# The Fourier branch's input in a two-mixer encoder layer: 128-position chunks transposed with the position transform's matrix in place of the identity, and the shift added to the transform's column of frequency zero

## Chip, cores, metric

One Trainium2 chip, 8 cores, one launch. The metric is the device time of the slowest core in microseconds (us). Each core runs the same program on three sequences' worth of 2048 positions: its own prompt sequence and half of a longer workload (cores 0 to 3: one sample sequence of 4096; cores 4 to 7: two more prompt sequences). The cores exchange nothing.

## What is computed

```python
mod = jax.nn.silu(c) @ w_ada + b_ada
shift, scale, gate = jnp.split(mod, 3, axis=-1)
h = rmsnorm(x, norm_g) * (1.0 + scale[:, None, :]) + shift[:, None, :]
z = h @ w_in                                            # (B, S, IN_WIDTH)
a, ga, u, v, gb, ma, mb = jnp.split(z, IN_SPLITS, axis=-1)
y_a = fourier_branch(a, w_fmix, b_fmix) * jax.nn.silu(ga)   # fft2 over (positions, 128 group channels), real part
y_b = sgu_branch(u, v, ...) * jax.nn.silu(gb)
merged = jax.nn.sigmoid(ma) * (y_a @ w_pa) + jax.nn.sigmoid(mb) * (y_b @ w_pb)
out = x + gate[:, None, :] * (merged @ w_out)               # then a final rmsnorm
```

D_MODEL is 1024, the Fourier branch is 512 wide. The change touches only how `a`, transformed over 128 positions, is made.

## The kernel before

Every engine's program is an order written out by hand: `S.op`, `S.pe` and `S.dma` append to the engine's stream and put in the semaphore waits that the named regions ask for. So each engine does its own work strictly in the order of the calls.

**The A stage** makes the Fourier input. It runs twice: as `A` (block 1: 16 chunks of 128 positions, the own prompt sequence) near the start, and as `A2` (block 0: 32 chunks) in the middle, between tile T = 3 and tile T = 4 of the main loop. Both handle groups of four chunks, `body()`, with q counting groups and j the chunk in a group. Per chunk: a load of 128x1024 fp32 (`load_to`, a ring of 8 slots in A, 6 in A2), a sum of squares on ScalarE (`sq`, L421, two chunks a call), two tiny operations on GpSimd for 1/rms (L408, L410), a scaling into bf16 on VectorE (`sc`, L427). Per group: `fe` transposes the four scaled chunks on TensorE with the identity (32 transposes of 128x128, L462, into 4 banks of bf16, two 512-column halves a bank) and moves each of the 8 halves to the tile hT with the adaLN factor and shift (4 on VectorE L475, 4 on ScalarE L480). Per chunk again: `a_proj` projects with 8 matmuls of 512 columns (L505), VectorE moves the result to bf16 (L313), `stage1` multiplies by the position transform's matrix F (one matmul of 512 columns, L515), the result is moved to bf16 (L311 on ScalarE or L313 on VectorE in turn) and written to DRAM (`Gd`, L518). `stage1` of a chunk is kept in `pend` and issued after the next chunk's `a_proj`; `flush` issues the last one.

PSUM has 8 banks, `ps0` to `ps7`. `newbank()` hands them out in turn to whatever is issued next, so a matmul group must wait until the bank that was handed out eight calls earlier has been emptied:

```python
    def newbank():
        b = bank_ctr[0] % 8
        bank_ctr[0] += 1
        return b
```

While a group is projected, the next one is made ready (`fe(q + 1)`), and the one after that is scaled (`sc`) and squared (`sq`). In A2 two `out_chunk`s of tile T = 3 come before the body and one after q = 0 and after q = 1 (`hooks`): 16 matmuls L621, two additions on VectorE L631, a square on ScalarE L657, later a scaling L663 on VectorE (`finish`).

**After a block.** `s3_begin` reads all of `Gd` back (L538) once its last write has landed; `s3_single`/`s3_joint` (L575; L550, L560) do the second step of the transform from there. Block 1 is followed by the V section of two tiles (L734, then L747 on ScalarE empties its four banks), then projections L724 and the tables of `late_tabs` (the last is b_s, read by L383). Block 0 is followed by tile T = 4: V section, two L724 groups, then L550. The first L804 comes when the second step is through. The rest, to the end of the kernel, is the main loop, one tile of 512 positions after another. The w_in sections for later are loaded by GpSimd's queue from hooks of block 1 (`hooks1`).

Of the kernel before, what the change touches and what calls it, by code (L numbers as in the profile page):

```python
# [170 lines left out]
def _consts(kind):  # L171
# [11 lines left out]
    c["E0"], c["E1"] = bf(_joint(kind)), bf(_single())  # L183
    return c
# [26 lines left out]
def build_nc():  # L211
# [30 lines left out]
    E1 = din("E1", [128, 16 * 128 + 64], BF16)  # L242
    gate_d = nc.dram_tensor("gate_d", [3, D], F32)
# [16 lines left out]
    id3_sb = sb("id3_sb", [3, 3], F32)  # L260
    bfm_sb = sb("bfm_sb", [128, 4], F32)
# [93 lines left out]
    tab(F_sb, Fm.ap())  # L355
    S.dma("sp", tabs[:1], "s_tab", writes=["tabs"])
# [136 lines left out]
    def a_ev(k):  # L493
        return O_SGA + 1024 * (k % 2)

    def g_ev(f, k):
        ring = [O_SIG + 1024 * i for i in range(4)] + [O_SGA + 2048, O_SGA + 3072]
        if f:
            ring += [O_MG + 1024 * i for i in range(6)]
        return ring[k % len(ring)]  # L500

    def a_proj(hoff, j, f, m, N1):
# [40 lines left out]
    def s3_joint(blk, goff, eoff):  # L543
# [14 lines left out]
        if blk == 0:  # L558
# [4 lines left out]
            for u in range(2):  # L563
                dst = Zv[:, u, :, :, :, 64:66].rearrange("p g r s e -> p (g r s) e")
                src = ps[b][:].rearrange("p (g u a e) -> p u g a e", g=4, u=2, e=2)[:, u]
                evict(dst.rearrange("p (g a) e -> p g a e", g=4), src, [("ps", b)], [("z", g, u) for g in range(4)], eng="dve")

    def s3_single(blk, goff, eoff):
# [12 lines left out]
        if blk == 0:  # L581
# [6 lines left out]
            evict(dst, src, [("ps", b)], [("z", g, 1) for g in range(4)])  # L588

# [263 lines left out]
    class ABlock:  # L853
# [3 lines left out]
        def __init__(self, f, nq, ring, N1, src, dst, xoffs, extra=()):  # L857
# [6 lines left out]
            self.pend = []  # L864
# [484 lines left out]
```

How the kernel before makes its waits and increments, by code:

```python
        def run(stream, e):  # L1227
            for it in stream:
                if it[0] == "wait":
                    e.wait_ge(sems[it[1]], it[2])
                elif it[0] == "raw":
                    it[1](e)
                else:
                    ins = it[1](e)
                    ins.then_inc(sems[it[2]], it[3])
```

## Time and profile before

| | |
|---|---|
| median of 3 timed runs | 1238.93 us (1237.38 to 1239.28) |
| profiled execution, span of the slowest core (core 3) | 1238.0 us |
| spans of the other cores | 1229.1 to 1236.5 us |
| TensorE matmul busy, share of the span | 97% |
| VectorE, ScalarE, GpSimd busy | 58%, 38%, 25% |
| A stage, block 1 (core 3) | PE at 49.6 to 99.1 us |
| A stage, block 0 (core 3) | PE at 443.5 to 537.3 us |

The profiled execution's time is its span, 1238.0 us, from the first to the last instruction of the slowest core; the timed runs' median lies 0.9 us above it. A row of the trace reads: start, duration, engine, line of the kernel, operation, output<-input, shapes, count, and in brackets the idle time of the engine just before and what ended it. Matmuls overlap, so a matmul's own duration is longer than its place in the row; the place is read from one start to the next.

### The profile page before, as it was taken

Reading aid. Unit: us, or ns where it says so; the run is one execution under the profiler, and the core shown is the slowest. Engines: PE = TensorE matmul, PEld = TensorE weight load, DVE = VectorE, ACT = ScalarE, POOL = GpSimd, SP = SyncE. Lnnn points to the kernel's source line nnn. Section 1 sums busy time; section 2 is a strip of 40 time slices with the busy share of each in tenths; the row PEclk is TensorE's granted clock in tenths of the full one; section 3 lists DMA queues with packets and bytes.
Section 4 is the critical chain, followed back from the end, with each engine's and each line's share of the span. In section 5 each row is a group of like instructions: output and inputs, shape, how many; then the busy total and the mean of one; then the engine's idle time right before and its main releaser. Section 6 shows DMA issues by size and latency. Waiting matters only on the chain.

```text
span 1238.0 us, 19716 instructions; the slowest of 8 cores (1229.1 to 1238.0 us)
## 1 busy us (share of the span) xinstructions
PE 1197.1 (97%) x6128; PEld 563.9 (46%) x6128; DVE 717.9 (58%) x1147; ACT 475.3 (38%) x820; POOL 303.5 (25%) x393
## 2 busy tenths in 40 slices
PE   5799999999999999999999999999999999999997
PEld 1354544444444455545444444444444444444443
DVE  0384495565666678848756446545567554455544
ACT  1484332323324377845333243234243333332322
POOL 0131122611121232201712212212217113122111
PEclk9899999999999999999999999999999999999999
DMA  9999896234564388657322502513254315033121
GB/s 283 275 242 173 200 168 168 78 107 150 151 173 153 102 275 272 224 158 163 83 88 69 137 35 77 129 51 103 86 123 116 120 68 137 36 98 105 52 85 69
DMA packets 91267, 166.59 MB, mean 135 GB/s; under 512 B 39834, under 2 KB 52506, under 8 KB 90014
## 3 DMA queue, kind: packets, MB, share of 16 engines
q1 hardware_dynamic: 80750, 138.98, 36.7%
q0 software_dynamic: 9120, 17.96, 9.6%
q10 hardware_dynamic: 1296, 8.40, 2.0%
q8 instruction: 52, 0.85, 0.3%
q14 instruction: 49, 0.40, 0.1%
HBM read 143.41 MB, written 31.47 MB: 141 GB/s over the span
## 4 chain that ended last, share of the span: by engine, by line
PE 85%; DMA 6%; DVE 4%; SPq 2%; issue 2%; POOL 1%; ACTq 0%; ACT 0%; DVEq 0%; POOLq 0%
PE ps L724 41%; PE ps L621 13%; PE ps L844 7%; PE ps L838 7%; PE ps L505 6%; PE ps L734 5%; DMA arena<-w_ada 3%; PE ps L462 2%; DMA arena<-xA 1%; DMA Gd<-arena 1%; DVE arena L815 1%; DVE arena L820 1%; SPq L538 1%; PE ps L804 1%; SPq L338 1%
## 5 line engine op out<-in xcount | busy, mean ns | idle before, releaser
L724 PE MATMUL ps<-arena 128*128 128x512 bf16 x2688 | 601.8, 379 | 0.5 <-ACT arena L747 0.3
L724 PEld LDWEIGHTS ps<-arena 128*128 128x128 bf16 x2688 | 262.1, 98 | 312.8 <-issue 3.6
L830 ACT ACTIVATE arena<-ps 128x512 bf16<-128x512 f32 x192 | 112.2, 596 | 243.7 <-PE ps L724 201.0
L849 POOL TENSOR_TENSOR arena<-arena 128x512 bf16<-128x512 bf16 x84 | 117.1, 1394 | 274.7 <-DVE arena L847 272.3
L621 PE MATMUL ps<-arena 128*128 128x512 bf16 x768 | 171.1, 379 | 0.0
L841 DVE TENSOR_TENSOR arena<-ps,arena 128x512 bf16<-128x512 f32 x96 | 66.1, 689 | 167.5 <-PE ps L838 165.5
L657 ACT ACTIVATE arena<-arena 128x1024 bf16<-128x1024 f32 x47 | 49.7, 1058 | 212.2 <-DVE arena L631 212.1
L408 POOL TENSOR_TENSOR stat<-stat,eps_sb 128x1 f32<-128x1 f32 (+1 forms) x113 | 30.7, 272 | 392.1 <-ACT arena L657 287.9
L421 ACT ACTIVATE arena<-arena 128x1024 bf16<-128x1024 f32 x96 | 101.5, 1057 | 62.9 <-DMA arena<-xB 43.0
L621 PEld LDWEIGHTS ps<-arena 128*128 128x128 bf16 x768 | 75.1, 98 | 90.3 <-issue 0.6
L427 DVE TENSOR_SCALAR arena<-arena,stat 128x1024 bf16<-128x1024 f32 x96 | 82.4, 885 | 50.7 <-POOL stat L410 50.3
L313 DVE CAST arena<-ps 128x512 bf16<-128x512 f32 (+2 forms) x150 | 81.3, 583 | 48.2 <-ACT arena L311 19.3
L838 PE MATMUL ps<-arena 128*128 128x512 bf16 x384 | 98.5, 379 | 4.2 <-DVE arena L820 2.5
L631 DVE TENSOR_TENSOR arena<-ps,arena 128x512 f32<-128x512 f32 x96 | 64.6, 687 | 61.9 <-PE ps L621 59.4
L844 PE MATMUL ps<-arena 128*128 128x512 bf16 x384 | 98.5, 379 | 0.5 <-DVE arena L793 0.5
L505 PE MATMUL ps<-arena 128*128 128x512 bf16 x384 | 93.9, 390 | 4.3 <-DMA arena<-w_in 4.3
L734 PE MATMUL ps<-arena 128*128 128x512 bf16 x384 | 84.8, 379 | 0.0
L754 ACT ACTIVATE arena<-ps 128x512 bf16<-128x512 f32 x96 | 54.4, 601 | 64.4 <-PE ps L724 60.2
L410 POOL TENSOR_TENSOR stat<-stat,mh_sb 128x1 f32<-128x1 f32 (+1 forms) x113 | 71.3, 631 | 16.9 <-POOL stat L408 1.3
L847 DVE TENSOR_TENSOR arena<-ps,arena 128x512 bf16<-128x512 f32 x96 | 66.1, 689 | 13.7 <-PE ps L844 9.6
L747 ACT ACTIVATE arena<-ps,bnag 128x512 bf16<-128x512 f32 x48 | 33.5, 779 | 89.8 <-DVE bnag L743 89.8
L311 ACT ACTIVATE arena<-ps 128x352 bf16<-128x352 f32 (+3 forms) x103 | 44.3, 489 | 48.5 <-PE ps L515 15.4
(82 smaller groups left out, 929.3 us busy)
## 6 DMA issues: line engine op xcount, KB each, us to landing
arena<-xB SPq DMA_DIRECT2D x96, 512.0 KB, 4.7
arena<-xA SPq DMA_DIRECT2D x48, 512.0 KB, 6.5
yu<-arena SPq DMA_DIRECT2D x47, 512.0 KB, 2.8
arena<-w_ada SPq DMA_DIRECT2D x24, 512.0 KB, 5.7
arena<-w_in POOLq DMA_DIRECT2D x9, 1024.0 KB, 16.8
arena<-w_ada ACTq DMA_DIRECT2D x8, 1024.0 KB, 23.2
Gd<-arena SPq DMA_DIRECT2D x48, 128.0 KB, 5.0
arena<-Gd SPq DMA_DIRECT2D x12, 512.0 KB, 9.6
```

The source lines that it names most:

```text
L313: S.op("dve", lambda e: e.tensor_copy(out=dst, in_=src), reads=reads, writes=writes)
L410: S.op("pool", lambda e: e.tensor_tensor(out=dst, in0=dst, in1=mh_sb[:, 0:n], op=ALU.pow), reads=wk + ["mh"], writes=wk)
L421: S.op("act", lambda e: e.activation(out=junk, in_=fv(XS[k], 1024), func=AF.Square, scale=0.03125, accum_out=stat[:, 0, si:si + 1]), reads ...
L427: S.op("dve", lambda e: e.tensor_scalar(out=xr, in0=fv(XS[k], 1024), scalar1=stat[:, 1, si:si + 1], scalar2=None, op0=ALU.mult), reads=gk( ...
L505: S.pe([lambda e, kc=kc: e.matmul(ps[b][:], lhsT=hT[:, kc, j * 128:(j + 1) * 128], rhs=w_in_sb[:, 0, kc, :], start=(kc == 0), stop=(kc == ...
L621: mm = [[lambda e, b=bs[half], dmc=dmc, half=half: e.matmul(ps[b][:], lhsT=tb.mg[:, dmc, j * 128:(j + 1) * 128], rhs=w_out_sb[:, dmc, half ...
L724: S.pe([lambda e, kc=kc: e.matmul(ps[b][:], lhsT=w_in_sb[:, sec, kc, col:col + 128], rhs=tb.hT[:, kc, :], start=(kc == 0), stop=(kc == 7)) ...
L734: S.pe([lambda e, kc=kc, b=b, j=j: e.matmul(ps[b][:], lhsT=tb.hT[:, kc, j * 128:(j + 1) * 128], rhs=w_in_sb[:, SEC["V"], kc, :], start=(kc ...
L830: S.op("act", lambda e, b=b, so=so: e.activation(out=bv(so, 512), in_=ps[b][:], func=AF.Sigmoid), reads=[("ps", b)], writes=gk(so, 1024))
L838: S.pe([lambda e, k=k: e.matmul(ps[b][:], lhsT=w_pa_sb[:, k, dmc * 128:(dmc + 1) * 128], rhs=tb.sga[:, k, :], start=(k == 0), stop=(k == 3 ...
L844: S.pe([lambda e, k=k: e.matmul(ps[b2][:], lhsT=w_pb_sb[:, k, dmc * 128:(dmc + 1) * 128], rhs=tb.sgb[:, k, :], start=(k == 0), stop=(k == ...
L849: S.op("pool" if dmc < 7 else "dve", lambda e: e.tensor_tensor(out=tb.mg[:, dmc, :], in0=tb.mg[:, dmc, :], in1=bv(sl[1], 512), op=ALU.add) ...
```

## The change

The transpose of a chunk becomes a matmul with the chunk as the stationary operand and F as the moving one (`fa_t`): it transposes and applies the position transform at once. So `a_proj`'s result is already what `stage1` made, and is moved and written to `Gd` directly; `stage1`, its bank, its second eviction, `pend` and `flush` go. The 48 matmuls L515 are gone.

A plain matmul's output is fp32, so a group's tile takes one bank for each of its 8 column blocks kc (128 columns of x for the four chunks), not half a bank. `fa` moves them with the factor alone: kc 1, 4, 7 on ScalarE, the other five on VectorE. Inside a body `fe(q + 1)` comes in two halves of four kc, one before the projection of chunk j = 1 and one before that of j = 2; before, all of it came before j = 2. The last `fe` of a block (positions of a main tile) is the old one. The projection's eviction now alternates ScalarE (even chunks) and VectorE (odd ones).

The shift is constant over positions, so it only adds to frequency zero: `shift_rows` splits it into two bf16 parts, `shift_cols` projects it (32 matmuls of 6 columns, once, after group q = 0 of block 1), and `shift_add` adds it to one column of the second step's result. `kz` is a small table with the factors (one more 1.5 KB load).

```diff
+    kz = [4.0, 32.0 ** 0.5, 0.0] if kind == "S" else [4.0, 4.0, 4.0]
+    c["kz"] = np.tile(np.array(kz, dtype=np.float32), (128, 1))
...
+    tab(kz_sb[:], kz.ap())
     S.dma("sp", tabs[:1], "s_tab", writes=["tabs"])
...
-    def a_ev(k):
-        return O_SGA + 1024 * (k % 2)
+    def fa_t(xoff, kc):
+
+        xr = bv(xoff, 4096).rearrange("p (j d) -> p j d", j=4)
+        b = newbank()
+        S.pe([lambda e, j=j: e.matmul(ps[b][:, j * 128:(j + 1) * 128], lhsT=xr[:, j, kc * 128:(kc + 1) * 128],
+                                      rhs=F_sb, start=True, stop=True) for j in range(4)],
+             reads=gk(xoff, 8192) + ["tabs"], writes=[("ps", b)])
+        return b
+
+    def fa(xoff, off, slot, kcs, banks=()):
+
+        hT = hview(off)
+        for n, kc in enumerate(kcs):
+            b = banks[n] if n < len(banks) else fa_t(xoff, kc)
+            hk = gk(off + 1024 * kc, 1024)
+            if kc % 3 == 1:
+                S.op("act", lambda e, b=b, kc=kc: e.activation(out=hT[:, kc, :], in_=ps[b][:], func=AF.Copy,
+                                                               scale=Gtab[:, kc, slot:slot + 1]),
+                     reads=[("ps", b), "Gtab"], writes=hk)
+            else:
+                S.op("dve", lambda e, b=b, kc=kc: e.tensor_scalar(out=hT[:, kc, :], in0=ps[b][:], scalar1=Gtab[:, kc, slot:slot + 1],
+                                                                  scalar2=None, op0=ALU.mult),
+                     reads=[("ps", b), "Gtab"], writes=hk)
+
+    def shift_rows():
+
+        S.op("dve", lambda e: e.tensor_copy(out=shl[:, :, 0, :], in_=modT[:, 0:8, :]), reads=["modT"], writes=["shl"])
+        S.op("dve", lambda e: e.tensor_tensor(out=shl[:, :, 1, :], in0=modT[:, 0:8, :], in1=shl[:, :, 0, :], op=ALU.subtract),
+             reads=["modT", "shl"], writes=["shl"])
+
+    def shift_cols():
+
+        b = newbank()
+        S.pe([lambda e, g=g, kc=kc: e.matmul(ps[b][:, 6 * g:6 * g + 6], lhsT=w_in_sb[:, 0, kc, g * 128:(g + 1) * 128],
+                                             rhs=shl[:, kc].rearrange("p v u -> p (v u)"), start=(kc == 0), stop=(kc == 7))
+              for g in range(4) for kc in range(8)], reads=["shl"] + wink[0], writes=[("ps", b)])
+        pv = ps[b][:, 0:24].rearrange("p (g v u) -> p g v u", g=4, v=2)
+        S.op("dve", lambda e: e.tensor_copy(out=zs[:], in_=pv[:, :, 0, :]), reads=[("ps", b)], writes=["zs"])
+        S.op("dve", lambda e: e.tensor_tensor(out=zs[:], in0=pv[:, :, 1, :], in1=zs[:], op=ALU.add), reads=[("ps", b), "zs"], writes=["zs"])
+        S.op("dve", lambda e: e.tensor_tensor(out=zs[:], in0=zs[:], in1=kz_sb[:].unsqueeze(1).to_broadcast([128, 4, 3]), op=ALU.mult),
+             reads=["zs", "tabs"], writes=["zs"])
+
+    def shift_add(u, slot):
+
+        zk = [("z", g, u) for g in range(4)]
+        v = Zv[:, u, :, 0, 0, 0:1]
+        S.op("dve", lambda e: e.tensor_tensor(out=v, in0=v, in1=zs[:, :, slot:slot + 1], op=ALU.add), reads=zk + ["zs"], writes=zk)
 
     def g_ev(f, k):
-        ring = [O_SIG + 1024 * i for i in range(4)] + [O_SGA + 2048, O_SGA + 3072]
+        ring = [O_SIG + 1024 * i for i in range(4)] + [O_SGA + 1024 * i for i in range(4)]
         if f:
             ring += [O_MG + 1024 * i for i in range(6)]
         return ring[k % len(ring)]
...
-        ao, go = a_ev(n), g_ev(f, n)
-        evict(bv(ao, 512), ps[b][:], [("ps", b)], gk(ao, 1024), eng="dve")
-
-        def stage1():
-            b1 = newbank()
-            S.pe([lambda e: e.matmul(ps[b1][:], lhsT=F_sb, rhs=bv(ao, 512), start=True, stop=True)],
-                 reads=gk(ao, 1024) + ["tabs"], writes=[("ps", b1)])
-            evict(bv(go, 512), ps[b1][:], [("ps", b1)], gk(go, 1024), eng=("act", "dve")[n % 2])
-            S.dma("sp", [lambda e: e.dma_start(out=dram_ap(Gd[f], m * 512, [[N1 * 512, 128], [1, 512]]), in_=bv(go, 512))],
-                  "s_gw%d" % ((go - O_SIG) // 1024 % 16), reads=gk(go, 1024), writes=[("G", f, m)])
-
-        return stage1
+        go = g_ev(f, n)
+        evict(bv(go, 512), ps[b][:], [("ps", b)], gk(go, 1024), eng=("act", "dve")[n % 2])
+        S.dma("sp", [lambda e: e.dma_start(out=dram_ap(Gd[f], m * 512, [[N1 * 512, 128], [1, 512]]), in_=bv(go, 512))],
+              "s_gw%d" % ((go - O_SIG) // 1024 % 16), reads=gk(go, 1024), writes=[("G", f, m)])
 
     def rowsA(m):
         return xA.ap()[m * 128:(m + 1) * 128, :]
...
-        def fe(self, g):
-            fe2(self.dst[g][0], self.dst[g][1], self.xoffs[g % 2])
+        def fe(self, g, half=None):
+            if g < self.nq:
+                fa(self.xoffs[g % 2], self.dst[g][0], self.dst[g][1], range(8) if half is None else range(4 * half, 4 * half + 4))
+            elif half != 0:
+                fe2(self.dst[g][0], self.dst[g][1], self.xoffs[g % 2])
 
         def body(self, hooks):
 
             for q in range(self.nq):
                 for j in range(4):
-                    if j == 2:
-                        self.fe(q + 1)
-                    st1 = a_proj(self.dst[q][0], j, self.f, 4 * q + j, self.N1)
-                    if self.pend:
-                        self.pend.pop(0)()
-                    self.pend.append(st1)
+                    if j in (1, 2):
+                        self.fe(q + 1, j - 1)
+                    a_proj(self.dst[q][0], j, self.f, 4 * q + j, self.N1)
                     if j % 2 == 0:
                         self.sc(2 * q + j // 2 + 4)
                         self.sq(2 * q + j // 2 + 5)
                 if q in hooks:
                     hooks[q]()
 
-        def flush(self):
-            while self.pend:
-                self.pend.pop(0)()
-
...
     hooks1 = {
+        0: shift_cols,
         1: lambda: w_sec(1, after=[("aq", 1, 6)]),
...
-    fe0 = fe_t(A.xoffs[0])
+    fb0 = [fa_t(A.xoffs[0], kc) for kc in range(4)]
...
-    fe_e(fe0, hoffs[0], 0)
+    fa(A.xoffs[0], A.dst[0][0], A.dst[0][1], range(8), fb0)
+    shift_rows()
...
-    A.flush()
     s3_begin(1)
...
-        v_section(tb, (lambda: (A2.flush(), s3_begin(0))) if T == 4 else None)
+        v_section(tb, (lambda: s3_begin(0)) if T == 4 else None)
```

In `s3_joint` and `s3_single` a `shift_add` call follows the eviction of the extra columns (three calls in all).

In what follows, p0 to p3 are the projections of a group's four chunks, k0 to k7 the eight transposing steps of the next group.

TensorE in block 0, one group (q = 1) before: L505 is a projection, L515 `stage1`, L462 the transposes.

```order
L505 MATMUL ps2<-arena 128x512 x8
L515 MATMUL ps3<-arena 128x512
L505 MATMUL ps4<-arena 128x512 x8
L515 MATMUL ps5<-arena 128x512
L462 MATMUL ps6<-arena 128x128 x8
L462 MATMUL ps7<-arena 128x128 x8
L462 MATMUL ps0<-arena 128x128 x8
L462 MATMUL ps1<-arena 128x128 x8
L505 MATMUL ps2<-arena 128x512 x8
L515 MATMUL ps3<-arena 128x512
L505 MATMUL ps4<-arena 128x512 x8
L515 MATMUL ps5<-arena 128x512
```

The same engine in block 0, one group (q = 2) of the change: L557 is a projection, L504 a transposing step.

```order
L557 MATMUL ps6<-arena 128x512 x8
L504 MATMUL ps7<-arena 128x128 x4
L504 MATMUL ps0<-arena 128x128 x4
L504 MATMUL ps1<-arena 128x128 x4
L504 MATMUL ps2<-arena 128x128 x4
L557 MATMUL ps3<-arena 128x512 x8
L504 MATMUL ps4<-arena 128x128 x4
L504 MATMUL ps5<-arena 128x128 x4
L504 MATMUL ps6<-arena 128x128 x4
L504 MATMUL ps7<-arena 128x128 x4
L557 MATMUL ps0<-arena 128x512 x8
L557 MATMUL ps1<-arena 128x512 x8
```

Both groups take twelve banks. Before, p2 (third L505) takes ps2, which p0 had; now p2 (third L557) takes ps0, which k1 had, and k7 takes ps7, which k0 had.

ScalarE at the same places. Before (L421 squares, L311 an eviction after `stage1`, L480 evictions of hT):

```order
L421 ACTIVATE arena,stat<-arena 128x1024 x2
L311 ACTIVATE arena<-ps5 128x512
L480 ACTIVATE arena<-ps7,modT,Gtab 128x512 x2
L480 ACTIVATE arena<-ps1,modT,Gtab 128x512 x2
L421 ACTIVATE arena,stat<-arena 128x1024 x2
L311 ACTIVATE arena<-ps5 128x512
```

Now, the group shown for TensorE (L317 evictions of projections, L428 squares, L516 evictions of hT):

```order
L317 ACTIVATE arena<-ps6 128x512
L428 ACTIVATE arena,stat<-arena 128x1024 x2
L516 ACTIVATE arena<-ps0,Gtab 128x512
L516 ACTIVATE arena<-ps4,Gtab 128x512
L516 ACTIVATE arena<-ps7,Gtab 128x512
L317 ACTIVATE arena<-ps0 128x512
L428 ACTIVATE arena,stat<-arena 128x1024 x2
```

The eviction of k1 (L516 from ps0) now stands behind the eviction of p0 and two squares, and p2 follows it in ps0.

TensorE at the start of block 0, before: four banks for `fe(0)`, then the first `out_chunk`.

```order
L462 MATMUL ps5<-arena 128x128 x8
L462 MATMUL ps6<-arena 128x128 x8
L462 MATMUL ps7<-arena 128x128 x8
L462 MATMUL ps0<-arena 128x128 x8
L621 MATMUL ps1<-arena 128x512 x8
```

And with the change, L667 being the same `out_chunk`:

```order
L504 MATMUL ps6<-arena 128x128 x4
L504 MATMUL ps7<-arena 128x128 x4
L504 MATMUL ps0<-arena 128x128 x4
L504 MATMUL ps1<-arena 128x128 x4
L504 MATMUL ps2<-arena 128x128 x4
L504 MATMUL ps3<-arena 128x128 x4
L504 MATMUL ps4<-arena 128x128 x4
L504 MATMUL ps5<-arena 128x128 x4
L667 MATMUL ps6<-arena 128x512 x8
```

The eight steps take all eight banks, and the `out_chunk` takes ps6 of k0 again.

## Rows read from the trace of the kernel before

**Rows 1.** Page: TensorE's line, and the chain that ended last by engine.

```profile
PE 1197.1 (97%) x6128; PEld 563.9 (46%) x6128; DVE 717.9 (58%) x1147; ACT 475.3 (38%) x820; POOL 303.5 (25%) x393
...
PE 85%; DMA 6%; DVE 4%; SPq 2%; issue 2%; POOL 1%; ACTq 0%; ACT 0%; DVEq 0%; POOLq 0%
```

**Rows 2.** Core 3, timeline of block 0, TensorE, part of one group.

```profile
491.47 1.95 PE L462 MATMUL ps<-arena 128*128 128x128 bf16 x32
...
493.25 1.89 PE L505 MATMUL ps<-arena 128*128 128x512 bf16 x8
...
494.98 0.38 PE L515 MATMUL ps<-arena 128*128 128x512 bf16 x1
...
495.19 1.89 PE L505 MATMUL ps<-arena 128*128 128x512 bf16 x8
```

**Rows 3.** Core 3, the same stretch, ScalarE and VectorE.

```profile
492.62 2.79 ACT L480 ACTIVATE arena<-ps,modT,Gtab 128x512 bf16<-128x512 bf16 x4 [0.24 <-PE ps L462]
...
493.20 1.89 DVE L475 TENSOR_SCALAR arena<-ps,Gtab,modT 128x512 bf16<-128x512 bf16 x4
...
495.29 1.07 ACT L421 ACTIVATE arena<-arena 128x1024 bf16<-128x1024 f32 x1
495.32 1.29 DVE L313 CAST arena<-ps 128x512 bf16<-128x512 f32 x2 [0.22 <-PE ps L505]
...
496.54 1.06 ACT L421 ACTIVATE arena<-arena 128x1024 bf16<-128x1024 f32 x1
...
497.60 0.58 ACT L311 ACTIVATE arena<-ps 128x512 bf16<-128x512 f32 x1
```

**Rows 4.** Core 3, timeline, start of block 0.

```profile
443.53 1.95 PE L462 MATMUL ps<-arena 128*128 128x128 bf16 x32
...
445.24 1.42 DVE L427 TENSOR_SCALAR arena<-arena,stat 128x1024 bf16<-128x1024 f32 x2
445.31 7.07 PE L621 MATMUL ps<-arena 128*128 128x512 bf16 x32
```

**Rows 5.** Core 3, timeline, block 0 after an out_chunk: p0, then ScalarE.

```profile
465.01 1.89 PE L505 MATMUL ps<-arena 128*128 128x512 bf16 x8
...
467.99 1.06 ACT L421 ACTIVATE arena<-arena 128x1024 bf16<-128x1024 f32 x1
```

**Rows 6.** Core 3, TensorE from tile T = 4's V section to the first L804.

```profile
535.36 1.89 PE L734 MATMUL ps<-arena 128*128 128x512 bf16 x8
...
549.08 1.61 PE L550 MATMUL ps<-arena 128*128 128x128 bf16 x16 [2.97 <-DMA arena<-Gd]
...
570.20 1.06 PE L804 MATMUL ps<-arena 128*128 128x352 bf16 x6
```

**Rows 7.** Core 4, the same places.

```profile
527.29 1.89 PE L734 MATMUL ps<-arena 128*128 128x512 bf16 x8
...
561.37 1.06 PE L804 MATMUL ps<-arena 128*128 128x352 bf16 x6
```

**Rows 8.** Core 3, TensorE in block 1: after its first projections, and its end.

```profile
58.72 0.59 PE L515 MATMUL ps<-arena 128*128 128x512 bf16 x1 [3.10 <-DVE arena L313]
...
62.52 2.98 PE L505 MATMUL ps<-arena 128*128 128x512 bf16 x8
...
97.10 1.95 PE L462 MATMUL ps<-arena 128*128 128x128 bf16 x32 [0.77 <-DVE arena L427]
```

**Rows 9.** Core 3, timeline: four matmuls of 64 columns, and what follows.

```profile
127.62 0.28 PE L583 MATMUL ps<-arena 128*128 128x64 bf16 x4
127.74 3.62 PE L724 MATMUL ps<-arena 128*128 128x512 bf16 x16
```

**Rows 10.** Core 3, one stretch (busy us, then clock, DMA share, GB/s), and TensorE's wait behind it.

```profile
96.00:138.70 42.70, 39.98 (x247) 20.28 (x245) 17.93 (x37) 17.00 (x28) 5.30 (x8) 1.00 1.04 212
...
138.74 0.46 PE L383 MATMUL ps<-arena 128*128 128x128 f32 x2 [1.50 <-DMA arena<-b_s]
```

**Rows 11.** Core 3, loads of x in block 0, 31 of them.

```profile
DMA to landing us min/median/max: 4.5/6.2/10.7
```

More of the change, by code:

```diff
@@ L242, in build_nc @@
     E1 = din("E1", [128, 16 * 128 + 64], BF16)
+    kz = din("kz", [128, 3])
     gate_d = nc.dram_tensor("gate_d", [3, D], F32)
@@ L260, in build_nc @@
     id3_sb = sb("id3_sb", [3, 3], F32)
+    kz_sb = sb("kz_sb", [128, 3], F32)
+    shl = sb("shl", [128, 8, 2, 3], BF16)
+    zs = sb("zs", [128, 4, 3], F32)
     bfm_sb = sb("bfm_sb", [128, 4], F32)
@@ L566, in s3_joint @@
                 evict(dst.rearrange("p (g a) e -> p g a e", g=4), src, [("ps", b)], [("z", g, u) for g in range(4)], eng="dve")
+                shift_add(u, 1 + u)
     def s3_single(blk, goff, eoff):
@@ L588, in s3_single @@
             evict(dst, src, [("ps", b)], [("z", g, 1) for g in range(4)])
+            shift_add(1, 0)
     class TB:
@@ L863, in __init__ @@
             self.si = {}
-            self.pend = []
         def load_to(self, n, after=()):
```

## The prediction, made before the run

> **What bounds the kernel now.** I read the page first: TensorE is busy 97% of the span and holds 85% of the chain that ended last [rows 1]. So a matmul that goes is worth its time where TensorE is what is waited for, and a new wait of TensorE costs its length. Then the timeline of TensorE in both A stages. In block 0 it never pauses: p0 of a group starts 1.78 us after the 32 transposes, L515 1.73 us after that, the next projection 0.21 us later [rows 2]. A group of four chunks is therefore 4 x (1.73 + 0.216) + 1.79 = 9.57 us. The helpers have some room in it [rows 3]: ScalarE spends 4 x 0.70 (L480) + 2 x 0.5 (L311) + 2 x 2.31 (two squares from the start of the first to the next operation: 1.25 + 1.06) = 8.4 us, VectorE 4 x 0.47 (L475) + 6 x 0.645 (L313) + 4 x 0.705 (L427) = 8.6 us. Block 1 instead ends in a stretch whose DMA is full (share 1.04 from 96 to 138.7 us) and behind which TensorE waits 1.50 us for b_s [rows 10]. Block 0 ends in a wait of 2.97 us for Gd on core 3 [rows 6].
>
> **What goes.** 48 matmuls of 0.216 us. In block 0, 31 of them stand ahead of the V section: 31 x 0.216 = 6.7 us. Each chunk's VectorE eviction goes too (48 x 0.645 us), but VectorE is not what TensorE waited for.
>
> **What the transposing steps cost.** 32 matmuls of 128 columns stay 32 matmuls of 128 columns, 1.79 us. Their evictions now read fp32: for VectorE 0.645 instead of 0.47 us (L313's row is the same shape), for ScalarE between L311's 0.58 and L480's 0.70; I take 0.65. Per group VectorE then needs 7 x 0.645 + 4 x 0.705 = 7.3 us, ScalarE 3 x 0.65 + 2 x 0.5 + 4.62 = 7.6 us, in 4 x 1.73 + 1.79 = 8.71 us. Throughput is enough; order is the trouble.
>
> **The wait that the banks make.** The order shows p2 taking the bank of k1, and k1's eviction standing on ScalarE behind p0's eviction and two squares. From p0's end: 0.34 to the eviction's start (a projection ends at 494.98, its eviction starts at 495.32 [rows 2, 3]), 0.5 for it, 2.31 for the squares, 0.65 for k1, and a release of TensorE that has no row here (0 to 0.34; I take 0.15): 3.95 us. TensorE is at p2 after 0.89 + 1.73 + 0.89 = 3.51 us. So p2 stands still about 0.45 us in every group that has squares behind p0 (bounds 0.2 and 0.75). The Trainium skill, "VectorE: DVE Perf Modes", section on the TRN2 errata, gives a ScalarE operation from PSUM (172 + 512) / 1.2 GHz = 0.57 us, an estimate by that page; the trace's L480 is slower, and by the page the seven waits of block 0 would be some 0.6 us shorter in all.
>
> Block 0 group by group. q = 3 to 6: 4 x 0.45 = 1.8 us. q = 0, 1, 2 follow an out_chunk, whose square is ahead of p0's eviction on ScalarE. ScalarE was through it late: the next operation started 2.98 us after p0's start [rows 5], where p0's eviction could start at 1.73 + 0.34 = 2.07. That would add 0.9 to 0.45; VectorE is less loaded now, so I take 1.0 us each (0.5 to 1.4), 3.0 us. q = 7 has no squares and no halves.
>
> At the start of block 0, `fe(0)` takes all eight banks and the first out_chunk needs the bank of k0. k0's eviction stands on VectorE behind L427, which ran from 445.24 for 1.41 us, then 0.645 and 0.15: 447.45. The out_chunk started at 445.31 before [rows 4]. That is 2.1 us (1.5 to 2.3; both ends by the same row).
>
> Sum of block 0: 2.1 + 3.0 + 1.8 - 6.7 = +0.2 us.
>
> **The V section of tile 4.** From its start to the first L804 it was 570.20 - 535.36 = 34.84 us on core 3 [rows 6] and 34.08 us on core 4 [rows 7], where Gd was not late; there the four V banks and ScalarE set the length. Now the last Gd write follows p3 of q = 7 by one eviction, not by a projection, a matmul and two evictions, some 2.3 us sooner, so core 3 gets core 4's length, less one L515: 33.86. That is -1.0 us.
>
> **Block 1.** Before, p1 ran while VectorE still waited for loads, and all 32 transposes came after 58.72. Now k0 to k3 stand ahead of p1, and both wait for the scaling. From 58.1 us at the low clock (1.2 GHz; the 32 transposes took some 3.4 us, 107 ns each, from there to p2 [rows 8]) I get 1.7 for k0 to k3, 3.4 for p1, 1.5 for k4 to k7, 1.73 for p2: p2 ends at 66.4, against 62.52 + 2.8 = 65.3, +1.1 us, less one L515. `shift_cols` has no row of its width. The nearest is L583: four matmuls of 64 columns in 0.12 us, 30 ns each [rows 9]; 32 of them are 1.0 us. The Trainium skill, "TensorE: Matmul & The Clock Gate", section "Wait — 56ns, not 53.3ns?", puts the least distance of two matmuls at about 25 ns; by that it would be 0.8 us, an estimate. Upper bound: 56 ns as for 128 columns, 1.8 us. Then two groups with the bank wait, 0.9 us, against 14 L515 (3.0 us) and the 0.77 us wait for L427 [rows 8], which goes since one VectorE eviction less stands ahead. In all +0.9 + 1.0 + 0.9 - 3.0 - 0.8 = -1.0 us at the V section. Core 3 can't keep it: what bounds 138.74 is the DMA, full from 96 us on with the same bytes [rows 10]; TensorE only waits longer. I credit 0.3 us.
>
> **At nothing:** `shift_rows` (two small VectorE operations while it waits for loads; uncovered 0.4 us), the kz load (ahead of loads that land later), three `shift_add`s (0.2 us each, in VectorE's idle time in tile 4; uncovered 0.6 us).
>
> **Sum.** +0.2 - 1.0 - 0.3 = -1.1 us. The profiled span of 1238.0 becomes 1236.9; the timed median was 0.9 us above the span, so 1238.93 - 1.1 = 1237.8 us. No change and change can be told apart here from about 0.2%, 2.5 us, on.
>
> **Rivals.**
> - *The evictions come in time.* ScalarE or VectorE is some tenths quicker in this order, and p2 never waits; only the 2.1 us at the start stay. -6.7 + 2.1 - 1.0 - 0.3 = -5.9: 1233.0 us. For it: each wait is a difference of two sums near 4 us. Against: the order of ScalarE's work is fixed, and its squares alone are 2.31 us. 0.25.
> - *TensorE keeps everything*, the start and block 1 too (lead 1.0 + 0.9 at b_s): -6.7 - 1.0 - 1.9 = -9.6, 1229.3 us. Against it speak the full banks at the start and the full DMA. 0.08.
> - *Slower: a late load now stops TensorE.* A square that waits for its x holds k1's eviction, and with it p2. A slot's load is issued some 3.6 us into a group and squared 2.5 us into the next: 9.1 + 2.5 - 3.6 = 8.0 us for a load that took 6.2 us in the median and 10.7 at most [rows 11], while the same bytes go in less time. It decides from 8.0 us on; one load of 10.7 us costs 2.7. Two of them in block 0: 1237.8 + 5.4 = 1243.2 us. For it: the rate rises by some 5%. Against: TensorE's waits give the time back. 0.18.
> - The forecast: 0.45, own range 1235.5 to 1240.0. The rest, 0.04, is nothing I name.
>
> **How the numbers follow.** Faster holds the two quick rivals and a little of the forecast, 0.36; slower the late loads and a little of it, 0.22; same 0.42. The range runs from just under the first rival, 1232.5, to half way into the slow one, 1241.5: the bounds of the bank waits (0.2 to 0.75 and 0.5 to 1.4) alone give -2.5 to +2.4 us.
>
> **What would show it.** In the changed kernel's timeline of TensorE: the first out_chunk of block 0 starting about 2.1 us late, released by VectorE; p2 waiting 0.4 to 0.5 us for ScalarE in q = 3 to 6 and about 1 us in q = 0 to 2; the stretch from V section to L804 at 33.9 us on core 3; the wait for b_s at over 2 us. If p2's row has no idle time, the bank argument is wrong and the first rival holds. If ScalarE's squares are released by DMA, the slow one does.

## The result, and the profile after

The changed kernel took 1243.81 us (median of five runs) beside 1238.93 us: a ratio of 1.0032, 95% interval 1.002 to 1.0044. A second comparison with more runs (r1 below) gave 1.0016 (1.0006 to 1.0027). So it is slower by 0.2 to 0.3%, some 2 to 4 us, where 1.1 us of gain was forecast; the median lies above the range. Ratios leave out the executions in which a whole die ran at a lower clock, one of these five (the median of the other four is 1242.7 us).

The page of the changed kernel, its slowest core (again core 3): TensorE's line, its granted clock in 40 slices, and the chain that ended last by engine.

```profile
PE 1192.3 (96%) x6112; PEld 559.4 (45%) x6112; DVE 709.8 (57%) x1119; ACT 463.6 (37%) x808; POOL 297.8 (24%) x393
...
PEclk9799999999999999999999999999999999999999
...
PE 84%; DMA 5%; DVE 3%; issue 2%; SPq 2%; ACT 2%; POOL 1%; ACTq 0%; DVEq 0%; POOLq 0%
```

TensorE is busy 4.8 us less than in [rows 1], and the span is 2.0 us longer. What goes does go: the rest is idle time, and matmuls at half clock that hide in "busy". Span and mean granted clock of three of its cores:

```profile
core 0: 1231.6 us, clock 0.993
...
core 3: 1240.0 us, clock 0.989
...
core 6: 1232.9 us, clock 0.995
```

A clock below 1 is time at the lower of TensorE's two levels, 1.2 instead of 2.4 GHz: 0.989 of 1240.0 us is 2 x 0.011 x 1240.0 = 27 us of it. Over all cores of the timed executions that the ratios use, it was 15.3 us a core for the kernel before (32 executions) and 22.7 us for the changed one (8, in r1). In the medians of these, the mean of a core's span rose from 1235.2 to 1237.6 us. One profile's slowest core says little here: cores differ by 8 us.

So I read stages on all eight cores. A stage runs from its first matmul to that of the next: first projection of block 1, V section, first z matmul (L804, now L850), first step of block 0, V section of tile 4, its first z matmul. What follows takes 668 to 669 us in each kernel. Means over the cores, us, and in the last column the time at 1.2 GHz between the first and the last of these points:

| kernel | block 1 | V to z | z to block 0 | block 0 | V to z, tile 4 | low clock |
|---|---|---|---|---|---|---|
| before | 47.4 | 50.0 | 292.0 | 91.8 | 34.4 | 8.5 |
| changed | 46.2 | 51.4 | 293.1 | 91.4 | 34.8 | 15.9 |
| r1 changed again | 46.6 | 51.6 | 292.9 | 91.6 | 35.0 | 16.6 |

(The changed kernel's five stages add up to 516.9 and 517.7 us, against 515.6.)

**Block 0** went as it was forecast in kind. Its start, core 3, TensorE:

```profile
445.27 1.95 PE L504 MATMUL ps<-arena 128*128 128x128 bf16 x32
449.20 1.02 PE L667 MATMUL ps<-arena 128*128 128x512 bf16 x4 [1.98 <-DVE arena L520]
```

The same core, p1, k4 to k7 and the projections behind them in a later group, then ScalarE at that place:

```profile
493.69 1.89 PE L557 MATMUL ps<-arena 128*128 128x512 bf16 x8
495.42 0.83 PE L504 MATMUL ps<-arena 128*128 128x128 bf16 x12
496.51 0.38 PE L504 MATMUL ps<-arena 128*128 128x128 bf16 x4 [0.26 <-DVE arena L520]
496.73 5.34 PE L557 MATMUL ps<-arena 128*128 128x512 bf16 x24
```

```profile
493.11 0.60 ACT L317 ACTIVATE arena<-ps 128x512 bf16<-128x512 f32 x1 [0.57 <-PE ps L557]
493.61 1.05 ACT L428 ACTIVATE arena<-arena 128x1024 bf16<-128x1024 f32 x1
...
495.90 1.83 ACT L516 ACTIVATE arena<-ps,Gtab 128x512 bf16<-128x512 f32 x3
```

The first out_chunk waits 1.98 us for k0's eviction (2.1 foretold). In the later groups the wait sits one step earlier than I said: k7 waits 0.26 us for the bank of k0, emptied by VectorE; p2 then comes just in time for k1's. All six waits of L557 for L516 on this core, 2.4 us, are in the second of these rows (the view of line L516, and of L520 on VectorE):

```profile
L516 ACT ACTIVATE arena<-ps,Gtab x36: 667/680/692, 45.9 to 524.7; 128x512 bf16<-128x512 f32 x36
...
  PE ps L557: 2.4, 6
```

```profile
L520 DVE TENSOR_SCALAR arena<-ps,Gtab x60: 733/743/751, 45.9 to 526.2; 128x512 bf16<-128x512 f32 x60
```

On core 6 a square of ScalarE waited for its load, and with it k1's eviction and p2, which is what the slow rival foretold:

```profile
497.01 1.06 ACT L428 ACTIVATE arena<-arena 128x1024 bf16<-128x1024 f32 x1 [1.42 <-DMA arena<-xA]
```

```profile
500.12 2.10 PE L557 MATMUL ps<-arena 128*128 128x512 bf16 x9 [1.41 <-ACT arena L516]
```

**Where it lost.** The V section to z: core 1, TensorE's wait for b_s and the stretches behind it (busy us of each engine, then the clock):

```profile
138.32 0.46 PE L390 MATMUL ps<-arena 128*128 128x128 f32 x2 [2.26 <-DMA arena<-b_s]
```

```profile
139.00:142.00 3.00, 3.00 (x18) 2.86 (x17) 0.00 (x0) 1.50 (x4) 0.00 (x0) 0.50 0.15 52
142.00:146.00 4.00, 4.00 (x26) 2.03 (x25) 1.62 (x3) 0.03 (x1) 2.68 (x4) 0.96 0.11 4
```

TensorE stood 2.26 us and then ran 3 us at clock 0.50. The same happens at the start of block 0, core 0, on both sides of the out_chunk's start at 440.30:

```profile
436.00:440.70 4.70, 2.50 (x36) 2.13 (x36) 4.28 (x8) 3.74 (x6) 1.62 (x3) 1.00 1.03 403
440.70:444.00 3.30, 3.30 (x9) 1.20 (x8) 2.57 (x4) 0.47 (x2) 0.89 (x2) 0.51 1.01 345
```

And in tile 4, core 3, where Gd is no longer late (2.97 us in [rows 6]) and many short waits follow one another, as they did before on six of the eight cores:

```profile
551.41 0.87 PE L594 MATMUL ps<-arena 128*128 128x128 bf16 x8
552.65 0.38 PE L594 MATMUL ps<-arena 128*128 128x128 bf16 x4 [0.38 <-ACT arena L317]
553.71 0.38 PE L594 MATMUL ps<-arena 128*128 128x128 bf16 x4 [0.67 <-DVE arena L319]
554.67 3.47 PE L770 MATMUL ps<-arena 128*128 128x512 bf16 x8 [0.58 <-ACT arena L317]
557.98 1.06 PE L594 MATMUL ps<-arena 128*128 128x128 bf16 x16
558.87 1.89 PE L770 MATMUL ps<-arena 128*128 128x512 bf16 x8
```

Eight matmuls took 3.47 us at 554.67 and 1.89 us at 558.87: that is one loss of 1.6 us that no wait shows.

### The profile page after: what moved, and what is told of

Read it like the earlier page. It is cut to its first block, busy times and chain, and to the rows that moved or that the text cites. A ratio compares the mean times of both kernels' runs of the same rounds, so it can differ in the third digit from the quotient of the medians.

```text
span 1240.0 us, 19694 instructions; the slowest of 8 cores (1231.6 to 1240.0 us)
## 1 busy us (share of the span) xinstructions
PE 1192.3 (96%) x6112; PEld 559.4 (45%) x6112; DVE 709.8 (57%) x1119; ACT 463.6 (37%) x808; POOL 297.8 (24%) x393
## 4 chain that ended last, share of the span: by engine, by line
PE 84%; DMA 5%; DVE 3%; issue 2%; SPq 2%; ACT 2%; POOL 1%; ACTq 0%; DVEq 0%; POOLq 0%
PE ps L770 42%; PE ps L667 13%; PE ps L890 7%; PE ps L884 7%; PE ps L557 6%; PE ps L780 6%; DMA arena<-w_ada 3%; DMA arena<-xA 1%; PE ps L504 1%; SPq L344 1%; DVE arena L861 1%; DVE arena L866 1%; PE ps L850 1%; SPq L582 1%; ACT arena L428 1%
## 5 line engine op out<-in xcount | busy, mean ns | idle before, releaser
L667 PE MATMUL ps<-arena 128*128 128x512 bf16 x768 | 171.1, 379 | 2.0 <-DVE arena L520 2.0
L703 ACT ACTIVATE arena<-arena 128x1024 bf16<-128x1024 f32 x47 | 49.7, 1058 | 216.8 <-DVE arena L677 216.7
L428 ACT ACTIVATE arena<-arena 128x1024 bf16<-128x1024 f32 x96 | 101.2, 1054 | 64.5 <-DMA arena<-xB 42.6
L415 POOL TENSOR_TENSOR stat<-stat,eps_sb 128x1 f32<-128x1 f32 (+1 forms) x113 | 27.8, 246 | 400.3 <-ACT arena L703 292.8
L667 PEld LDWEIGHTS ps<-arena 128*128 128x128 bf16 x768 | 75.0, 98 | 92.5 <-issue 2.7
L557 PE MATMUL ps<-arena 128*128 128x512 bf16 x384 | 89.8, 387 | 7.0 <-DMA arena<-w_in 4.4
L319 DVE CAST arena<-ps 128x352 bf16<-128x352 f32 (+2 forms) x102 | 50.6, 537 | 41.1 <-ACT arena L317 19.3
L417 POOL TENSOR_TENSOR stat<-stat,mh_sb 128x1 f32<-128x1 f32 (+1 forms) x113 | 67.9, 601 | 16.9 <-POOL stat L415 0.8
L317 ACT ACTIVATE arena<-ps 128x352 bf16<-128x352 f32 (+3 forms) x103 | 44.5, 491 | 51.0 <-PE ps L557 17.8
```

The costliest lines, as they stand in the source:

```text
L417: S.op("pool", lambda e: e.tensor_tensor(out=dst, in0=dst, in1=mh_sb[:, 0:n], op=ALU.pow), reads=wk + ["mh"], writes=wk)
L428: S.op("act", lambda e: e.activation(out=junk, in_=fv(XS[k], 1024), func=AF.Square, scale=0.03125, accum_out=stat[:, 0, si:si + 1]), reads ...
L557: S.pe([lambda e, kc=kc: e.matmul(ps[b][:], lhsT=hT[:, kc, j * 128:(j + 1) * 128], rhs=w_in_sb[:, 0, kc, :], start=(kc == 0), stop=(kc == ...
L667: mm = [[lambda e, b=bs[half], dmc=dmc, half=half: e.matmul(ps[b][:], lhsT=tb.mg[:, dmc, j * 128:(j + 1) * 128], rhs=w_out_sb[:, dmc, half ...
```

## The experiments

Each was timed in five rounds beside the kernel before; ratios are to that kernel.

**r1**, the changed kernel once more.

> The changed kernel itself, once more. If its loss is real, its ratio is again about 1.003 (1242.5 to 1244.5 us beside 1239), and the cores' mean time at the low TensorE clock is again about 21 to 24 us against some 15 us of the kernel before. If the first comparison was an accident of which core came out slowest, the ratio falls within 1.001 of one.

Measured: 1.0016 (1.0006 to 1.0027), 22.7 us of low clock a core against 15.3. The ratio lies between the two cases named; its interval and the low clock say that the loss is real, nearer to 2 us than to 5.

**r2, r3**: one block at a time. The switch:

```diff
+    NEW = {1: False, 0: True}      # r2; r3: {1: True, 0: False}
...
-            if g < self.nq:
+            if g < self.nq and NEW[self.f]:
                 fa(self.xoffs[g % 2], self.dst[g][0], self.dst[g][1], range(8) if half is None else range(4 * half, 4 * half + 4))
```

(and the old `a_proj` with `stage1` for the block that isn't NEW; its shift is added as before. `shift_cols` stays in both.)

> Block 1 in the old form (identity, stage1), block 0 changed, shift_cols kept. Clock theory (the loss is time at TensorE's low clock, made in block 1's start and behind its longer wait for b_s): the low-clock time falls back to some 15 us a core, and the time is 1238 to 1239.5. Bank theory (the loss is block 0's waits for PSUM banks, 2.0 us at its start and 2.4 us behind the k1 evictions): 1242 to 1244, as the changed kernel.

> Block 1 changed, block 0 in the old form. Clock theory: low-clock time of 21 us or more a core as in the changed kernel, and 1242 to 1244 us. Bank theory: block 0 as before (91.8 us), 1238 to 1240 us.

Measured: r2 1.0000 (0.9991 to 1.001), low clock 17.6 us; r3 1.0012 (0.9998 to 1.0026), 22.2 us. The extra low clock comes with block 1, and so, it seems, does most of the loss (r3's interval just includes no loss; the stages below say the same): the clock theory's side. But r2 gained nothing either from 31 matmuls fewer, and the bank theory has its share there.

**r4**: banks free.

```diff
+    ACT_KC = (3, 5, 7)
...
-            if kc % 3 == 1:
+            if kc in ACT_KC:
...
-            A2.fe(0)
+            A2.fe(0, 0)
             A2.sq(3)
             out_chunk(tb, T, 0, OS[0])
+            A2.fe(0, 1)
```

(`ACT_KC` holds in block 1 too.)

> The changed kernel with k1's eviction on VectorE (ScalarE takes k3, k5, k7) and the first out_chunk between the two halves of fe(0). Bank theory: the waits of TensorE for L516 and the 2.0 us at the out_chunk go, block 0 takes 86.5 to 87.5 us instead of 90.8 to 91.3, and the time is 1238 to 1239.5. Rival: VectorE, now with the first three steps of a half, is late itself, p2 or p3 waits for it, and block 0 stays over 90 us: 1242 or more. The clock theory expects the shorter block and no change of the low-clock time.

Measured: 0.9997 (0.9985 to 1.001). Block 0 takes 89.1 us, no core's clock falls in it, and low clock elsewhere is as high as in the changed kernel (22.1 us). So the banks, beside r1, cost about 2 us of time. The block did not reach the 86.5 to 87.5 us expected: VectorE is now late in places (rows under r14).

From here on the runs stand on a second baseline: the DMA that transposes the input of tiles T = 2 and T = 4 to 11 is a plain copy of the same bytes. These runs leave out that transpose, so the tiles named compute other values than the reference's.

> A second baseline: the kernel before, where the transposing DMA of the tiles T = 2 and T = 4 to 11 is a plain copy of the same bytes (those tiles' inputs are so not transposed, and what they compute is not the reference's; all else is). Nothing waits for these copies if TensorE's order is kept: the time is that of the kernel before within 0.1%, and the stages up to the first z matmul of T = 4 take the same. If the copy lands late, T = 2 or T = 5 shows a wait and the baseline moves by that.

> The changed kernel on the same baseline (plain copy in place of the transposing DMA, so the tiles T = 2 and T = 4 to 11 compute other values). Beside the second baseline it should stand as the changed kernel stood beside the kernel before, a ratio of 1.0015 to 1.003, with 21 to 24 us of low clock a core against 15.

Measured: r9 1.0003 (0.9994 to 1.0012), r10 1.0018 (1.0009 to 1.0027); low clock 15.7 and 22.5 us. The baseline is neutral, and the loss stands on it too.

**r11**: VectorE's instructions moved by four places.

```diff
+    pad = sb("pad", [128, 4], F32)
...
     shift_rows()
+    for i in range(4):
+        S.op("dve", lambda e, i=i: e.memset(pad[:, i:i + 1], 0.0), writes=[("pad", i)])
```

> As r10, with four one-column memsets on VectorE added near the start, so that every later VectorE instruction stands four places further on. In four traces so far VectorE shows a pause of 0.40 us between two instructions at the same places of its stream, whatever stands there (numbers 315, 571, 699, 955, 1083, 1467, counted from zero, a multiple of 64 apart). If that pause is one of the place, it leaves the chain before the merge of the first pair: TensorE's wait at 172 to 178 us is 1.8 us again instead of 2.2, the low clock behind it goes, and the time falls by 0.5 to 1 us. If the 2.2 us come of what the change computes (shift_add, or the order), they stay.

What it is about: VectorE ahead of the first merge, in the kernel before (core 5), changed (core 1) and r11 (core 0):

```profile
168.34 0.82 DVE L793 TENSOR_TENSOR arena<-arena 128x512 bf16<-128x512 bf16 x1
169.32 0.76 DVE L815 TENSOR_TENSOR arena<-arena 128x256 f32<-128x256 bf16 x2 [0.17 <-DVE arena L793]
```

```profile
168.76 0.82 DVE L839 TENSOR_TENSOR arena<-arena 128x512 bf16<-128x512 bf16 x1
170.10 0.76 DVE L861 TENSOR_TENSOR arena<-arena 128x256 f32<-128x256 bf16 x2 [0.52 <-DVE arena L839]
```

```profile
166.28 0.82 DVE L841 TENSOR_TENSOR arena<-arena 128x512 bf16<-128x512 bf16 x1
167.27 0.76 DVE L863 TENSOR_TENSOR arena<-arena 128x256 f32<-128x256 bf16 x2 [0.17 <-DVE arena L841]
```

0.52 us of idle time between the same two operations instead of 0.17, and in r11 0.17 again. TensorE's wait behind that chain, same kernels and cores:

```profile
177.48 1.02 PE L838 MATMUL ps<-arena 128*128 128x512 bf16 x4 [1.65 <-DVE arena L788]
```

```profile
178.26 1.02 PE L884 MATMUL ps<-arena 128*128 128x512 bf16 x4 [2.01 <-DVE arena L834]
```

```profile
175.43 1.02 PE L886 MATMUL ps<-arena 128*128 128x512 bf16 x4 [1.66 <-DVE arena L836]
```

The mechanism is right, on all eight cores: 1.66 instead of 2.01 us, and no core's clock falls at 172 to 181 us (2 of 8 in r10, 4 of 8 in r4 and in r12). The gain isn't to be seen in the time: 1.0021 (1.001 to 1.0032), though the cores' mean span is 1.2 us under r10's (1235.5 against 1236.7). The stage from z to block 0 itself took 292.4 us in the mean, as in r10 (292.2): at its other wait, near 407 us, four cores of r11 stood for 1.15 to 2.75 us, where three of r10 stood for 0.9 to 1.7.

**r12**: later weights held back.

```diff
-    w_sec(6)
+    w_sec(6, after=["tab2"])
```

> As r10, with one wait more: GpSimd's loads of w_in section 6, w_pa and w_pb start only when the late tables (b_s among them) have landed. Theory that block 1's lead is lost to a full DMA and then to the clock: the wait of L390 for b_s (1 to 3 us in the changed kernel) goes, the low clock just behind it goes, the stretch from the V section to the first z matmul falls from 51.5 to 49.5 us in the mean over the cores, and the time by 1.5 to 2 us. Rival: the weights held back are late themselves and TensorE waits for them at the merge: no gain or a loss.

Measured: 1.0021 (1.0011 to 1.0031), V to z 51.8 us: missed altogether, and the edit could not have helped. In r10, without it, the same loads were already issued behind b_s, on core 6 at 142.30 us, where TensorE's wait for b_s had ended at 137.70:

```profile
142.30 0.82 POOL L382 DMA_DIRECT2D arena<-w_in  x1 [27.33 <-DVE arena L402]
```

Core 1 of r12 still waits:

```profile
137.28 0.46 PE L390 MATMUL ps<-arena 128*128 128x128 f32 x2 [2.92 <-DMA arena<-b_s]
```

So r12 tests nothing. What b_s stands behind is to be seen in SP's queue (core 6, r12: start, time to issue):

```profile
105.91 9.63 SPq L583 DMA_DIRECT2D arena<-Gd  x4
115.58 9.38 SPq L344 DMA_DIRECT2D arena<-cosC  x1
...
130.10 0.87 SPq L344 DMA_DIRECT2D arena<-b_s  x1
```

b_s leaves only at 130.1 us, behind the 2 MB of Gd.

**r13**: so the tables go first.

```diff
     A.fe(5)
+    late_tabs()
     s3_begin(1)
...
-    late_tabs()
```

> As r10 (the changed kernel, plain copy in place of the transposing DMA, so the tiles T = 2 and T = 4 to 11 compute other values), with the late tables (b_s among them) issued on SP's queue before the 2 MB of Gd are read back instead of behind them. In r12 SP gave out the first table only when the Gd reads let it (its issue took 9.4 us) and b_s left at 130.1 us. Theory that b_s is late by its place in the queue: the wait of L390 for b_s goes on all cores, the low clock behind it goes, V section to first z falls from 51.4 to 49.5 us in the mean, the time by 1.5 to 2 us (ratio to r10 0.9985). Rival: the DMA is full anyway, and the wait only moves to Gd at the first s3_single.

Measured: 1.0043 (1.0028 to 1.0059). The rival holds: the wait moves to Gd and grows (core 0):

```profile
134.37 1.87 PE L621 MATMUL ps<-arena 128*128 128x128 bf16 x16 [7.12 <-DMA arena<-Gd]
```

V to z takes 58.0 us, and the low clock rises to 26.7 us. The stretch from 96 us on is bound by the bytes it moves, and b_s stood better behind Gd than ahead of it.

**r14**: block 1 in the old form, block 0 changed as in r4.

> On the second baseline (plain copy): block 1 in the old form, block 0 changed with free banks (k1 on VectorE, first out_chunk between the halves of fe(0)). By the sums so far (block 1 new costs some 2 us, the banks cost 2 us, the removed matmuls of block 0 are worth 6.7 less what is left of the waits) 2 to 2.5 us under the baseline: ratio to the kernel before 0.998. Bank theory alone, with block 1 blameless, gives that of the changed kernel with free banks, 0.9997.

Measured: 0.9983 (0.9971 to 0.9994), low clock 16.1 us, as expected. It is the only kernel of the study whose interval lies below that of no change: 0.7 to 3.6 us faster than the one before. TensorE, core 0, block 0's start and one later group:

```profile
438.01 1.06 PE L505 MATMUL ps<-arena 128*128 128x128 bf16 x16
439.80 3.61 PE L699 MATMUL ps<-arena 128*128 128x512 bf16 x16 [0.74 <-DVE arena L927]
...
486.75 0.38 PE L505 MATMUL ps<-arena 128*128 128x128 bf16 x4 [0.61 <-DVE arena L523]
487.40 5.34 PE L560 MATMUL ps<-arena 128*128 128x512 bf16 x24 [0.28 <-DVE arena L523]
```

The out_chunk now waits 0.74 us for the merge's last VectorE operation, which fe(0) covered before. With k0 to k2 all on VectorE, k7 and p2 wait for it.

**r15, r16**: sums of the edits above, both with the tables first (both were set up together with r13, so before its result).

> On the second baseline: both blocks changed, banks free, tables first, VectorE moved by four. If the causes add up: 0.9997 less 0.0015 (b_s) less 0.0005 (VectorE), ratio 0.9975 to 0.998 to the kernel before, and a low-clock time near 17 us a core instead of 22. If the slower start of block 1's clock is what matters (10 to 12 us at the low clock between the first projection and the V section, against 7 before), it stays at 0.999 to 1.0.

> r14 with the tables first. Block 1 in the old form waits for b_s only on some cores (1.5 us on 2 or 3 of 8), so this should be 0 to 0.5 us under r14: ratio 0.9975 to 0.998 to the kernel before. If the Gd reads become late instead, it is slower than r14.

Measured: 1.0034 (1.0021 to 1.0046) and 1.0031 (1.0017 to 1.0045). Both carry r13's wait for Gd (V to z 57.8 and 56.5 us), so they only confirm that in the old form of block 1 too: r16 is r14 plus one moved call, and its ratio is higher by 0.0048, or 6 us. r15 so says nothing on the sum that it was meant for.

## Why the prediction was wrong

**The step that failed** is the premise of the whole sum, "a new wait of TensorE costs its length". The waits came much as foretold, but behind them the clock fell in about a third of the cores, which no term holds. That made two terms wrong: the stretch to z ("TensorE only waits longer; I credit 0.3 us") lost 0.9 us, and the stretch from z to block 0, put at nothing, lost 1.2, in part because a wait there grew. The third wrong term, tile 4's -1.0 us (it measured +0.5), took for a late Gd what was a fall of the clock in the kernel before. Together they miss by 3.9 us; block 0, better than forecast by 0.3, takes some of it back.

The stages of the other kernels, read as above (block 0 in the new form without free banks: r2; old: r3):

| kernel | block 1 | V to z | z to block 0 | block 0 | V to z, tile 4 | low clock |
|---|---|---|---|---|---|---|
| r2 | 48.5 | 49.3 | 291.6 | 92.1 | 34.9 | 9.3 |
| r3 | 46.1 | 51.6 | 292.1 | 91.8 | 34.3 | 13.7 |
| r4 | 46.4 | 52.5 | 293.8 | 89.1 | 34.8 | 16.5 |
| r9 | 46.8 | 50.3 | 291.3 | 91.8 | 34.5 | 8.3 |
| r10 | 46.8 | 51.4 | 292.2 | 91.9 | 35.0 | 16.7 |
| r12 | 46.8 | 51.8 | 292.8 | 91.8 | 35.0 | 16.6 |
| r14 | 47.7 | 49.4 | 291.6 | 89.1 | 34.5 | 7.6 |

Block 1's form decides the first three columns. Old (before, r2, r9, r14: 32 cores) 47.6 + 49.7 + 291.6; new (changed, r1, r3, r4, r10, r12: 48 cores) 46.5 + 51.7 + 292.8: **+2.0 us**. Block 0's form decides the last two. Old (before, r3, r9) 91.84 + 34.4; new (changed, r1, r2, r10, r12) 91.8 + 34.95: **+0.5 us**; with free banks (r4, r14) 89.1 + 34.7: -2.5 us. These three numbers give +2.5, +0.5, +2.0, -0.5 and -2.5 us for changed, r2, r3, r4 and r14. The times say +2 to +4, 0, +1.5, -0.4 and -2.1. (r11, r13, r15 and r16, which move something else in these stages, are left out.)

**Removed matmuls, -6.7 us in block 0**: right. From one matmul's start to the next (core 2, no low clock), the changed block 0 holds 5.9 us above the matmuls' own distance: 2.1 ahead of the out_chunk, 2.9 ahead of projections, 0.9 within transposing steps. 91.8 - 6.7 + 5.9 = 91.0, what that core took.

**Waits for banks, +6.9**: right in kind, 1 us too high. The start took 2.0 (2.1 said). After out_chunks p2 waited 0.62, 0.48 and 0.40 on core 3 (timeline), not 1.0 each: the two helpers were less late than I took them to be. From q = 3 on, some 0.3 to 0.6 a group (0.45 said), partly at k7 for VectorE, whose eviction takes 0.743 us instead of the 0.645 that I took from L313's shape. ScalarE's takes 0.680 (0.65 said). By the Trainium skill, "VectorE: DVE Perf Modes", section on the TRN2 errata, it would be 0.57 us, an estimate; the measurement decides against that figure here. In 22 of the 27 cores of these kernels (changed, r1, r2, r10, r12) whose clock stayed up, block 0 gained 0.6 to 1.0 us, better than my +0.2. But in 13 of their 40 cores the clock fell right behind the 2.0 us wait (in r11 and r13 in 3 and 2 of 8), in none of 24 with the old block 0 and none of 16 with free banks. The 13 took 92.5 us or more. That brings the mean to 91.8: no gain. That the edits of r4 take away the wait and the fall of the clock together is shown by r4 and r14.

**Tile 4, -1.0**: wrong. Gd came in time on most cores, but it had not been what made core 3 longer. In the kernel before, core 7 waited 1.45 us for Gd and took the same 34.1 us as core 4; core 3's clock was 0.50 right behind its wait (the second row), and of the eight cores only the three with such a fall took more than 34.1 us:

```profile
541.11 1.06 PE L550 MATMUL ps<-arena 128*128 128x128 bf16 x16 [1.45 <-DMA arena<-Gd]
```

```profile
549.40:552.80 3.40, 3.40 (x23) 2.26 (x21) 0.85 (x2) 2.15 (x6) 0.00 (x0) 0.50 0.78 224
```

The stretch, 34.2 us in the changed kernel where the clock stays up, is held by the four evictions of the V section and a string of waits of 0.2 to 0.7 us, and the clock fell in 3 to 5 of 8 cores (35.4 us) where it had in 1 to 3 with the old block 0. I had put core 4's shape and one L515 less together and had not asked what the clock does in it. Why it falls more often there, with the same string of waits, is not shown.

**Block 1, lead 1.0**: right (1.1 in the mean; 46.0 instead of 49.5 us on core 3). `shift_cols` took 0.81 us for its 32 matmuls (between the first and the last of these rows, core 3), 25 ns each:

```profile
68.15 0.95 PE L533 MATMUL ps<-shl,arena 128*128 128x6 bf16 x32
68.96 1.89 PE L557 MATMUL ps<-arena 128*128 128x512 bf16 x8
```

I had 1.0 from 64-column matmuls. The Trainium skill, "TensorE: Matmul & The Clock Gate", section "Wait — 56ns, not 53.3ns?", had it right: by that rule 0.8, and the trace agrees.

**"TensorE only waits longer; I credit 0.3 us"**: wrong, +0.9. The bytes do bound that stretch (r13). But a longer wait was not free. TensorE now waits up to 3.1 us for b_s, and in 17 of 48 cores (1 of 32 with block 1 in the old form) the clock falls behind it. In the other 31 the stretch is 1.1 us longer, which just takes back the lead of 1.1; the 17 take it from there to a loss of 0.9 at z.

**z to block 0, at nothing**: wrong, +1.2 us, by something I didn't look for. A pause of VectorE came to lie on the chain ahead of the first merge and made TensorE's wait there 0.35 us longer (r11). Behind this wait of 2.01 us the clock fell in 18 of 48 cores, in four of them also behind one near 408 us, ahead of which VectorE waits for loads of w_ada in either kernel; in none of 32 with block 1 in the old form did it fall at either. How much of the 1.2 us each of them makes is open: r11 took away the first and its falls, and its stage stayed long by the second.

In sum 7 to 8 us more of low clock a core. Some 4 us of it lie in block 1, whose length came out as forecast. The other four stages hold 4.8 us more (means of the same groups of cores); at half speed that is worth up to 2.4 of the 3.6 us between my -1.1 and the +2.5 of the stages, and the rest is in the waits themselves. My sum had every wait of the changed kernel at its own length and none at what follows it.

The rivals: "evictions in time" needed p2 without waits, and it had them after each out_chunk. "A late load stops TensorE" ends on the right side, and its mechanism is there, but small. In 11 of 40 cores (changed, r1, r2, r10, r12) squares of block 0 waited for a load, up to 1.75 us a core, and the five cores with a steady clock that did not gain 0.6 us are all among them. Where TensorE stood for it, the wait for k1 reached 0.3 to 1.9 us, some 0.2 us in the mean over all 40 cores, where the rival had 5.4. In the kernel before, seven of eight cores had such late squares too, up to 2.4 us, and TensorE never stood.

What the counts show: in the stretch to z, by each core's longest wait there (nearly always b_s's), the clock fell in none of the 25 cores with 1.9 us or less, in 17 of the 23 with more, and in all seven with over 2.5 us (changed, r1, r3, r4, r10, r12). At the first merge it fell behind 2.01 us in 18 of 48 cores (in none of 8 in r13), behind 1.66 to 1.72 us in none of 40 (before, r2, r9, r11, r14). In these runs, then, a few tenths of a wait went with whether the clock fell.

What stays open: why it falls behind one wait of 2.0 us and not behind another of the same length on another core; and whether the 4 us more of low clock in block 1 itself (11 instead of 7 us between first projection and V section, in spite of a shorter stage) come from the halves of `fe`. No run took that apart.

## To carry to other kernels

Where TensorE is busy 97% of the time, price a new wait at its length plus what the clock may cost behind it: here 2 us of waiting were followed in a third of the cores by 3.4 us at half speed, up to 1.7 us lost. An operation removed ahead of a stretch that is bound by DMA buys nothing, and a longer stop can make it a loss; r14 shows the better cut, the change in the block where TensorE itself is the bound, and banks arranged so that no step takes one whose eviction is queued behind squares. And when cores differ by 8 us, read a stage on all of them before believing a difference on one.

## What the runs showed of the hardware

VectorE pauses for 0.40 us at fixed places of its instruction stream, whatever stands there. Counted from zero with waits and all, those seen on all cores with no other reason were, among others, number 315 (changed, r3, r4, r12), 571, 955 and 1083 (r2), 699 (before, r9), 1467 (r3, r4, r12), and 443, 827 and 1211 in r11: 59 more than a multiple of 128 each time. Not every such place shows it: at number 571 of the changed kernel VectorE goes on after 0.04 us; why is not shown. Half way between them (379, 635 and 891 of the changed kernel) there is none. Which work a pause hits depends on how many instructions stand ahead, so an edit can move it onto a critical chain 100 us later. That the engine reads on in its instructions there would fit, but is only argued.

Half clock leaves no idle time in the rows: matmuls only take twice as long (3.47 us for eight instead of 1.89), so it has to be looked for in the granted clock.
